# Two RMS norms of a hybrid trunk step: VectorE adds six squared tiles, TensorE sums three tiles instead of eight

## The chip, the core and the metric

The kernel runs on one core of a Trainium2 chip. The metric is the device time of one execution in microseconds (us). Three runs of the kernel before gave 1952.31 us as the median (1949.84 to 1952.99).

## The reference, cut to what matters

A two-layer trunk over 128 context and 512 latent tokens, 640 in all, with 1024 channels. Every sub-layer (mixer, feed-forward, attention and convolution, experts) starts with an RMS norm over the channels, a scale and a shift, and ends with a gated residual add:

```
def rms_norm(x, g):
    xf = x.astype(jnp.float32)
    y = xf * lax.rsqrt(jnp.mean(xf * xf, axis=-1, keepdims=True) + EPS)
    return (y * g.astype(jnp.float32)).astype(x.dtype)
...
        hp = modulate(rms_norm(xp, norm1[layer]), mp[0], mp[1])
...
        xp = xp + mp[2] * yp
...
        hp = modulate(rms_norm(xp, norm2[layer]), mp[3], mp[4])
```

With two layers there are four such norms, numbered 0 to 3. The change is to norm 2 (ahead of the second layer's mixer) and norm 3 (ahead of the experts).

## The kernel before

Activations lie transposed: `xT` holds 8 depth tiles (KT = 8) of 128 channels, each 640 tokens wide. A norm's mean over channels is then a sum over the 128 partitions and over the 8 tiles. ScalarE (ACT) squares a tile into one of four buffers of `tmp` (`square`). TensorE (PE) multiplies a matrix of ones with it, in two halves of 320 tokens, and accumulates all tiles in two PSUM banks (`norm_mm`). The operands are fp32, and the profile has two records for each such matmul. VectorE (DVE) then forms mean plus epsilon (`norm_rs`, writing `rs`), ACT the square root, VectorE the reciprocal.

All other large matmuls take fp32 numbers apart into a high and a low part and run three passes (`passes`). Weights arrive in a ring of four slots `raw`; ACT writes the high part (`split_hi`), VectorE the low part (`split_lo`), two items ahead of PE. VectorE's finished low part frees the slot for the next load by SyncE (SP).

The order of the work is written out by hand, one program for each engine, with semaphores between them: `n_sq` counts squares, `n_mm` counts tiles that PE has summed, `evac` counts emptied PSUM banks, `gemm_out` finished matmul groups.

Norm 2 runs inside the second half of the feed-forward stage (f = 1). PE does eight down projections (`ff2`, m = 0 to 7), each giving one depth tile of the residual. For each m VectorE adds the residual (`ff2_evac`), splits the weights of m + 2 and scales the tile for the next layer; at m = 0, 1, 2 it also runs `accumulate`, 16 multiply-adds for the conditioning matrix. ACT splits, squares and scales (`norm2_hi`). PE sums tile m - 2 behind projection m and has tiles 5, 6 and 7 left at the end. The projection into the next layer starts without `rs`; only its later half waits for it.

Norm 3 comes after the second layer's output projection: four pairs of depth tiles, c = 0 to 3, each a `gemm_pair` of two token halves h. `residual_pair` adds each pair to `xT`. ACT squares tiles when their pair is done, behind its split for pair 3. PE sums all eight tiles after the last pair (`norm_pe(3)`), and all that follows (routing, experts) needs `rs`.

Of the kernel before, what the change touches and what calls it, by code (L numbers as in the profile page):

```python
# [12 lines left out]
ALU = mybir.AluOpType  # L13
ACT = mybir.ActivationFunctionType
# [5 lines left out]
KT = D // P  # L20
TP, TS = 128, 512
T = TP + TS
TT = T // P
TH = T // 2
# [27 lines left out]
EIN, EOUT, FF, OIN, OOUT, MOE = 0, 6, 10, 50, 57, 61  # L52
# [64 lines left out]
def hybrid_trunk_step(nc, a):  # L117

    ctx = ExitStack()
    with ctx:  # L120
# [14 lines left out]
        xT = place("xT", [P, KT, T])  # L135
# [19 lines left out]
        ones = place("ones", [P, P])  # L155
# [6 lines left out]
        tmp = place("tmp", [P, 4, PADW])  # L162
# [135 lines left out]
        ps = ctx.enter_context(nc.psum_tensor("ps", [P, 8, 512], F32))  # L298
# [12 lines left out]
        evac = sem("evac")  # L311
# [17 lines left out]
        n_sq = sem("n_sq")  # L329
        n_mm = sem("n_mm")  # L330
# [270 lines left out]
        def mod_bank(q):  # L601

            return 2 + q % 2

        def norm_bank(i):

            return 2 if i in (1, 2) else 0
# [182 lines left out]
        def _(act):  # L790
# [70 lines left out]
            def square(i, k, ready):  # L861

                if k >= 4:
                    act.wait_ge(n_mm, KT * i + k - 3)
                act.wait_ge(*ready)
                act.activation(tmp[:, k % 4, 0:T], xT[:, k, :], ACT.Square).then_inc(n_sq, 1)

            def squares(i, ready):

                for k in range(KT):  # L870
                    square(i, k, ready(k))
# [57 lines left out]
            for n in range(2):  # L929
                for c in range(NC):  # L930
# [4 lines left out]
                    for kind, (dst, b) in enumerate(((rr, BR), (ii, BI))):  # L935
                        for (lo_t, hi_t, cond) in SEGS:
                            last = act.activation(dst[:, c, lo_t:hi_t], gate_in(it, kind, cond),
                                                  ACT.Sigmoid, bias=par[:, 1, b + it:b + it + 1])
# [166 lines left out]
            for c in range(NC):  # L1105
# [3 lines left out]
                for lo_t, hi_t, cond in SEGS:  # L1109
                    p0 = (0, GC_S - 15)[cond]  # L1110
                    last = act.activation(tmp[:, c % 2, lo_t:hi_t], vp[:, c, p0:p0 + hi_t - lo_t], ACT.Square)
# [14 lines left out]
            for c in range(4):  # L1126
                if c < 2:
                    split_hi(OOUT + c + 2)
            squares(3, lambda k: (evac, 2 * (OOUT + k // 2 + 1)))
            root(3)  # L1130
            for k in range(KT):
                act.wait_ge(n_t, k + 1)
                for lo_t, hi_t, cond in SEGS:
                    last = act.activation(hf[:, k, lo_t:hi_t], tmp[:, 2 + k % 2, lo_t:hi_t], ACT.Identity, bias=mod[:, 1, 24 + k, cond:cond + 1])
# [204 lines left out]
        def _(pe):  # L1339
# [111 lines left out]
            def norm_mm(i, k):  # L1451
                pe.wait_ge(n_sq, KT * i + k + 1)
                for h in range(2):
                    last = pe.matmul(ps[:, norm_bank(i) + h, 0:TH], ones[:, :], tmp[:, k % 4, h * TH:(h + 1) * TH],  # L1454
                                     start=k == 0, stop=k == KT - 1, skip_group_check=True)
                last.then_inc(n_mm, 1)

            def norm_pe(i):
                for k in range(KT):
                    norm_mm(i, k)  # L1460

            pe.wait_ge(mats_in, 16 * 3)
            pe.transpose(ps[:, 1, 0:2 * KT], crow[:, :], ident[0:2 * KT, 0:2 * KT]).then_inc(par_turned, 1)

            for g in range(10):
# [7 lines left out]
                for k in range(4):  # L1473
                    last = pe.transpose(ps[:, X_BANKS[g % 3], k * P:(k + 1) * P], xrows[:, t, (4 * q + k) * P:(4 * q + k + 1) * P], ident)
# [6 lines left out]
            for s in range(3):  # L1481
                last = pe.transpose(ps[:, 5, s * P:(s + 1) * P], prow[:, s, :], ident)
# [10 lines left out]
            for it in range(2 * NC):  # L1493
                n, c = it // NC, it % NC
# [3 lines left out]
                for kind in range(2):  # L1498
                    for lo_t, hi_t, cond in SEGS:
                        p0 = (0, UA_S - 2)[cond]  # L1500
                        last = pe.matmul(gate_in(it, kind, cond), wg[:, 8 * n + 4 * kind + c, :],
                                         xc[:, c, p0:p0 + hi_t - lo_t], start=True, stop=True)
# [8 lines left out]
            for g in range(NC):  # L1511
# [3 lines left out]
                for lo_t, hi_t, cond in SEGS:  # L1515
                    p0 = (UB_P, UB_S)[cond]
                    last = pe.matmul(ps[:, 4 * (g % 2) + cond, 0:hi_t - lo_t], wp[:, g, :], ub[:, g, p0:p0 + hi_t - lo_t],
                                     start=True, stop=True)
# [70 lines left out]
            for f in range(2):  # L1589
                n0, s0 = FF + N_ITEM * f, (JT + KT) * f  # L1590
                for q in range(JT + 1):
                    ff13(q, n0 + q, s0 + min(q, JT - 1), (n_lo, KT) if f == 0 and q == 0 else None)
                for m in range(KT):
                    ff2(m, n0 + N_UP + m, s0 + JT + m, 2 * JT * (f + 1), 2 * (n0 + JT - 1) if m < 2 else None)
                    if f and m >= 2:
                        norm_mm(2, m - 2)

            norm_mm(2, KT - 2)
            norm_mm(2, KT - 1)
            for c in range(7):  # L1600
                begin(OIN + c)
                gemm_pair(c, OIN + c, (n_lo, 2 * KT) if c == 0 else None, True, None, 3 if c == 0 else None)
# [3 lines left out]
            for i in range(5):  # L1606
                pe.wait_ge(o_sq, i + 1)
                for h in range(2):
                    last = pe.matmul(ps[0:10, 4 + h, 0:TH], hsel[:, i, 0:10], tmp[:, i % 2, h * TH:(h + 1) * TH],
                                     start=i == 0, stop=i == 4, skip_group_check=True)  # L1610
# [3 lines left out]
            for t in range(4):  # L1614
                last = pe.transpose(ps[:, 4, t * P:(t + 1) * P], vf[:, (t + 1) * P:(t + 2) * P], ident)
# [56 lines left out]
            for s in range(NH * TT + 7):  # L1672
                if s < NH * TT:
                    h, t = s // TT, s % TT
# [4 lines left out]
                    if t == 0:  # L1679
                        last = pe.matmul(ps[:, 2 * (s % 2), 0:P], q, kf[r, 0:P], start=True, stop=True)  # L1680
                    else:
# [4 lines left out]
                        for i in range(2):  # L1686
                            cols = slice(i * TH, (i + 1) * TH)
                            pe.matmul(ps[:, 2 * (s % 2) + i, 0:TH], q, k_high[e][:, cols], start=True, stop=False)
                            last = pe.matmul(ps[:, 2 * (s % 2) + i, 0:TH], q, k_low[e][:, cols], start=False, stop=True)
# [9 lines left out]
            for c in range(NC):  # L1699
                for lo_t, hi_t, cond in SEGS:  # L1700
                    p0 = (0, GC_S - 15)[cond]
                    last = pe.matmul(ps[:, cond, 0:hi_t - lo_t], ones[:, :], vp[:, c, p0:p0 + hi_t - lo_t],
                                     start=c == 0, stop=c == NC - 1, skip_group_check=True)
            last.then_inc(l_mean, 1)
            for c in range(NC):
                pe.wait_ge(l_sq, c + 1)
                for lo_t, hi_t, cond in SEGS:
                    last = pe.matmul(ps[:, 2 + cond, 0:hi_t - lo_t], ones[:, :], tmp[:, c % 2, lo_t:hi_t],
                                     start=c == 0, stop=c == NC - 1, skip_group_check=True)
# [12 lines left out]
                begin(OOUT + c)  # L1722
                gemm_pair(c, OOUT + c)
            pe.wait_ge(evac, 2 * (OOUT + 3))
            norm_pe(3)

            pe.wait_ge(wr_l, 1)
            for k in range(KT):
# [325 lines left out]
        def _(dve):  # L2054
# [8 lines left out]
            def split_lo(c, i=0, parts=WHOLE, which=(0, 1)):  # L2063

                n = c + 4 * i
                for h in which:
                    dve.wait_ge(hi_done, 2 * n + h + 1)
                    dve.tensor_tensor(lo[c % 2][:, parts[h]], raw[ring_of(c) % 4][:, parts[h]], hi[c % 2][:, parts[h]].bitcast(F32),  # L2068
                                      ALU.subtract).then_inc(lo_done, 1)
# [63 lines left out]
            def mod_gain(layer, part):  # L2133
# [4 lines left out]
                                                    scalar=1.0, in1=par[:, 0, g0:g0 + KT], op0=ALU.add, op1=ALU.mult)  # L2138
                last.then_inc(mod_set, 1)

            def norm_rs(i):
                dve.wait_ge(n_mm, KT * (i + 1))
                b = norm_bank(i)
                dve.tensor_scalar(rs[:, :].rearrange("p (h t) -> p h t", h=2), ps[:, b:b + 2, 0:TH], 1.0 / D, EPS,
                                  ALU.mult, ALU.add).then_inc(n_var, 1)
                dve.wait_ge(n_std, i + 1)
                dve.reciprocal(rs[:, :], rs[:, :]).then_inc(n_rs, 1)
                dve.wait_ge(n_rs, i + 1)
# [6 lines left out]
            def scaled_lo(i, layer, which, k):  # L2155

                dve.wait_ge(n_hi, KT * i + k + 1)
                for lo_t, hi_t, cond in SEGS:
                    last = dve.scalar_tensor_tensor(out=hl[:, k, lo_t:hi_t], in0=xT[:, k, lo_t:hi_t], scalar=amod[:, layer, which, k, cond:cond + 1],  # L2159
                                                    in1=hh[:, k, lo_t:hi_t].bitcast(F32), op0=ALU.mult, op1=ALU.subtract)  # L2160
                last.then_inc(n_lo, 1)
# [216 lines left out]
            def accumulate(s):  # L2378
                if s in FF_STEPS:
                    mod_acc_of(20 + FF_STEPS.index(s))  # L2380
# [9 lines left out]
            for f in range(2):  # L2390
                n0, s0 = FF + N_ITEM * f, (JT + KT) * f
                for j in range(10):
                    ff13_evac(n0 + j, j, f)
                    split_lo(n0 + j + 2, 0, WHOLE if j < 8 else PART)
                    if j == 9:
                        split_lo(n0 + N_UP, 0, DOWN)
                    accumulate(s0 + j)
                ff13_evac(n0 + JT - 1, JT - 1, f)
                split_lo(n0 + N_UP + 1, 0, DOWN)
                accumulate(s0 + JT - 1)  # L2400
                if f:
                    mod_gain(1, 0)
                for m in range(KT):
                    ff2_evac(n0 + N_UP + m, m, s0 + JT + m)
                    if f and m == KT - 1:
                        scaled_lo(2, 1, 0, m)
                    split_lo(n0 + N_UP + m + 2, 0, DOWN if m < KT - 2 else WHOLE)
                    if f and m < KT - 1:
                        if m == 0:
                            shift_lo(2, 1, 0)  # L2410
                        scaled_lo(2, 1, 0, m)
                    accumulate(s0 + JT + m)
            mod_gain(1, 1)
            norm_rs(2)
# [151 lines left out]
            for c in range(4):  # L2566
                residual_pair(c % 2, OOUT + c, c, 1)
                if c < 2:
                    split_lo(OOUT + c + 2)
            norm_rs(3)  # L2570

            def t_of(k):
# [527 lines left out]
```

## Time and profile before

| what | value |
|---|---|
| median of three runs | 1952.31 us |
| profiled execution, its time | 1952.96 us |
| its span | 1951.0 us |
| PE matmuls, busy | 1720.1 us, 88% |
| VectorE, busy | 1325.5 us, 68% |
| ScalarE, busy | 805.2 us, 41% |
| matmuls of the norms (L1454) | 128 records, 0.43 us each, 36.0 us busy |

The busy sum of a matmul group counts overlapping ends: records follow each other faster than one lasts. How far apart they start, and what stands still meanwhile, is read from a timeline. Shares are averages over stages; what a change is worth is read in its own stage.

### The profile page before, as it was taken

The numbers are of one execution on the slowest core, as the hardware profiler recorded it, in microseconds if no ns is written. First come the engines' busy times: TensorE is split into PE (matmuls) and PEld (weight loads), VectorE is DVE, ScalarE is ACT, GpSimd is POOL, SyncE is SP. The second block draws the span as 40 slices with busy tenths as digits, with TensorE's granted clock in tenths as the row PEclk, the third lists the DMA queues.
The fourth block names the chain that finished last, engine by engine and source line by source line (L and its number), as shares of the span: only waits on it lengthen the run. The fifth ranks groups of instructions, "written<-read, shape, count | busy, mean of one in ns | idle before, by whom it ended". The sixth has DMA issues, their size and how long they took to land.

```text
span 1951.0 us, 32732 instructions
## 1 busy us (share of the span) xinstructions
PE 1720.1 (88%) x11279; PEld 1573.2 (81%) x11280; DVE 1325.5 (68%) x2392; ACT 805.2 (41%) x1295; POOL 283.4 (15%) x280
## 2 busy tenths in 40 slices
PE   6896799999999999997377796599999999999992
PEld 4893599999999999994144494399999898999992
DVE  3778746658878885468887336545787788875446
ACT  3426343221122222323356526244764677654331
POOL 2001100000000000019950000100220122111012
PEclk9897899999999999997589997799999999999995
DMA  9443224437754352521000012145996999966334
GB/s 280 145 152 116 79 76 140 122 111 232 228 163 146 111 158 73 145 66 43 3 1 1 1 44 104 45 120 169 293 300 194 282 338 336 320 198 211 115 97 169
DMA packets 312659, 288.90 MB, mean 148 GB/s; under 512 B 20874, under 2 KB 301802, under 8 KB 312468
## 3 DMA queue, kind: packets, MB, share of 16 engines
q1 hardware_dynamic: 299012, 251.90, 41.8%
q0 software_dynamic: 12272, 34.23, 5.4%
q8 instruction: 86, 1.41, 0.3%
q14 instruction: 105, 0.86, 0.1%
q10 hardware_dynamic: 1184, 0.51, 0.1%
HBM read 263.38 MB, written 23.20 MB: 147 GB/s over the span
## 4 chain that ended last, share of the span: by engine, by line
PE 74%; DVE 12%; issue 5%; ACT 4%; DMA 3%; SPq 0%; POOL 0%; DVEq 0%; ACTq 0%; POOLq 0%
PE ps L1341 19%; PE ps L1343 18%; PE ps L1342 18%; PE ps L1346 6%; PE ps L1347 3%; PE ps L1454 2%; DMA raw<-in_moe_w_dram 2%; DVE vp L2435 1%; DVE lo L2068 1%; PE ps L1404 1%; ACT hi L827 1%; PE ps L1666 1%; DMA raw<-in_w_mod_dram 1%; DVE hot L2671 1%; PE ps L1654 1%
## 5 line engine op out<-in xcount | busy, mean ns | idle before, releaser
L827 ACT ACTIVATE hi<-raw 128x1024 fp32r<-128x1024 f32 (+3 forms) x442 | 395.9, 919 | 512.1 <-PE ps L1343 436.7
L2068 DVE TENSOR_TENSOR lo<-raw,hi 128x1024 fp32r<-128x1024 f32 (+3 forms) x442 | 458.5, 1057 | 176.7 <-ACT hi L827 170.3
L1341 PE MATMUL ps<-h_wide,hi 128*128 128x320 f32 (+2 forms) x1728 | 540.2, 313 | 10.3 <-DVE h_wide L2159 4.8
L1343 PE MATMUL ps<-h_wide,lo 128*128 128x320 f32 (+2 forms) x1728 | 535.5, 310 | 0.0
L1342 PE MATMUL ps<-h_wide,hi 128*128 128x320 f32 (+2 forms) x1728 | 535.5, 310 | 0.0
L1341 PEld LDWEIGHTS ps<-h_wide,hi 128*128 128x128 f32 x1728 | 328.3, 190 | 13.0 <-issue 10.7
L1342 PEld LDWEIGHTS ps<-h_wide,hi 128*128 128x128 f32 x1728 | 328.3, 190 | 0.4 <-issue 0.2
L1343 PEld LDWEIGHTS ps<-h_wide,lo 128*128 128x128 f32 x1728 | 328.1, 190 | 0.0
L1341 PE MATMUL ps<-g_both,hi 128*128 128x320 f32 (+1 forms) x528 | 164.8, 312 | 2.6 <-DVE g_both L2376 2.6
L1343 PE MATMUL ps<-g_both,lo 128*128 128x320 f32 (+1 forms) x528 | 161.9, 307 | 0.0
L1342 PE MATMUL ps<-g_both,hi 128*128 128x320 f32 (+1 forms) x528 | 161.8, 307 | 0.0
L2118 DVE SCALAR_TENSOR_TENSOR acc_ff<-raw,cs,acc_ff 128x256 f32<-128x256 f32 x392 | 157.6, 479 | 0.0
L991 ACT ACTIVATE tmp<-tmp,bias 128x128 f32<-128x128 f32 (+2 forms) x66 | 28.9, 469 | 217.2 <-DVE tmp L2361 217.1
L1341 PE MATMUL ps<-hi,h_wide 128*128 128x256 f32 x352 | 103.9, 295 | 6.2 <-DVE lo L2068 3.4
L1346 PE MATMUL ps<-h_wide,hi 128*128 128x448 f32 (+1 forms) x352 | 106.8, 369 | 1.0 <-DVE lo L2068 1.0
L1341 PEld LDWEIGHTS ps<-g_both,hi 128*128 128x128 f32 x528 | 99.4, 188 | 3.6 <-DVE g_both L2376 3.1
L2435 DVE SCALAR_TENSOR_TENSOR vp<-gp,par,vp 128x655 f32<-128x655 f32 x90 | 100.9, 1121 | 1.9
L1343 PE MATMUL ps<-hi,h_wide 128*128 128x256 f32 x352 | 100.2, 285 | 0.0
L1342 PE MATMUL ps<-lo,h_wide 128*128 128x256 f32 x352 | 100.0, 284 | 0.0
L1342 PEld LDWEIGHTS ps<-g_both,hi 128*128 128x128 f32 x528 | 99.4, 188 | 0.4
L1343 PEld LDWEIGHTS ps<-g_both,lo 128*128 128x128 f32 x528 | 99.3, 188 | 0.0
L1347 PE MATMUL ps<-h_wide,lo 128*128 128x224 f32 (+1 forms) x352 | 90.9, 258 | 0.0
(383 smaller groups left out, 2773.5 us busy)
## 6 DMA issues: line engine op xcount, KB each, us to landing
raw<-in_moe_w_dram SPq DMA_DIRECT2D x160, 512.0 KB, 5.9
raw<-in_w_mod_dram SPq DMA_DIRECT2D x96, 512.0 KB, 4.6
raw<-in_moe_w_dram SPq DMA_DIRECT2D x96, 384.0 KB, 4.0
raw<-in_ff_w_dram SPq DMA_DIRECT2D x40, 512.0 KB, 4.7
raw<-in_moe_w_dram SPq DMA_DIRECT2D x64, 256.0 KB, 3.6
y_rows<-zeros POOLq DMA_DIRECT2D x22, 512.0 KB, 4.5
raw<-in_ev_w_in_dram SPq DMA_DIRECT2D x12, 512.0 KB, 8.0
raw<-in_ff_w_dram SPq DMA_DIRECT2D x16, 384.0 KB, 3.8
```

The lines of the kernel that those rows point to most:

```text
L827: act.activation(hi[c % 2][:, parts[h]], raw[slot][:, parts[h]], ACT.Copy).then_inc(hi_done, 1)
L991: last = act.activation(part, part, ACT.Silu, bias=bias[:, 0, 0, cond:cond + 1])
L1341: pe.matmul(out, w_hi, v_hi, start=first, stop=False, skip_group_check=True)
L1342: pe.matmul(out, w_hi, v_lo, start=False, stop=False, skip_group_check=True)
L1343: return pe.matmul(out, w_lo, v_hi, start=False, stop=last, skip_group_check=True)
L1346: pe.matmul(ps[:, bank, 0:2 * width].rearrange("p (a c) -> p a c", a=2), w_hi, both, start=first, stop=False, skip_group_check=True)
L1347: return pe.matmul(ps[:, bank, 0:width], w_lo, both[:, 0], start=False, stop=last, skip_group_check=True)
L1404: last = pe.matmul(ps[:, bank, at:at + 2], acc_of(q)[:, c, i * P:(i + 1) * P], ones[:, 0:2], start=True, stop=True, skip_group_check=True)
L1454: last = pe.matmul(ps[:, norm_bank(i) + h, 0:TH], ones[:, :], tmp[:, k % 4, h * TH:(h + 1) * TH], start=k == 0, stop=k == KT - 1, skip_gro ...
L2068: dve.tensor_tensor(lo[c % 2][:, parts[h]], raw[ring_of(c) % 4][:, parts[h]], hi[c % 2][:, parts[h]].bitcast(F32), ALU.subtract).then_inc( ...
L2118: ins = dve.scalar_tensor_tensor(out=out, in0=w[:, k, :], scalar=cs[:, k, c:c + 1], in1=out, op0=ALU.mult, op1=ALU.add)
L2435: ins = dve.scalar_tensor_tensor(out=vp[:, c, 0:conv_w], in0=gp[:, c, j:j + conv_w], scalar=w, in1=vp[:, c, 0:conv_w], op0=ALU.mult, op1=A ...
```

## The change

A buffer plan `square_in` keeps buffer 0 of `tmp` for the sum and turns tiles 1 to 7 through buffers 1 to 3. VectorE's new `sum_squares` adds the squares of tiles 1 to 5 into that of tile 0, and counts each on `n_mm`. PE's new `norm_sum` multiplies ones with three tiles: the sum, tile 6 and tile 7. At norm 2 the adds stand behind VectorE's scaling at m = 2 to 6, and PE's tiles all stand behind the last projection. At norm 3 the adds stand behind pairs 0, 1 and 2 (one, two, two), and ACT squares tiles 6 and 7 in two token halves, as their residuals come.

```diff
+        def square_in(i, k):
+
+            if i < 2:
+                return tmp[:, k % 4, 0:T]
+            return tmp[:, 1 + (k - 1) % 3 if k else 0, 0:T]
...
-                act.activation(tmp[:, k % 4, 0:T], xT[:, k, :], ACT.Square).then_inc(n_sq, 1)
+                act.activation(square_in(i, k), xT[:, k, :], ACT.Square).then_inc(n_sq, 1)
...
-            squares(3, lambda k: (evac, 2 * (OOUT + k // 2 + 1)))
+            for k in range(KT - 2):
+                square(3, k, (evac, 2 * (OOUT + k // 2 + 1)))
+            act.wait_ge(n_mm, KT * 3 + 4)
+            for h in range(2):
+                act.wait_ge(evac, 2 * (OOUT + 3) + h + 1)
+                for k in range(KT - 2, KT):
+                    last = act.activation(square_in(3, k)[:, h * TH:(h + 1) * TH], xT[:, k, h * TH:(h + 1) * TH], ACT.Square)
+                    if h:
+                        last.then_inc(n_sq, 1)
...
+            def norm_sum(i):
+
+                for k in (0, KT - 2, KT - 1):
+                    if k:
+                        pe.wait_ge(n_sq, KT * i + k + 1)
+                    else:
+                        pe.wait_ge(n_mm, KT * i + KT - 3)
+                    for h in range(2):
+                        last = pe.matmul(ps[:, norm_bank(i) + h, 0:TH], ones[:, :], square_in(i, k)[:, h * TH:(h + 1) * TH],
+                                         start=k == 0, stop=k == KT - 1, skip_group_check=True)
+                    last.then_inc(n_mm, 1)
...
-                    if f and m >= 2:
-                        norm_mm(2, m - 2)
-
-            norm_mm(2, KT - 2)
-            norm_mm(2, KT - 1)
+
+            norm_sum(2)
...
-            norm_pe(3)
+            norm_sum(3)
...
+            def sum_squares(i, k):
+
+                dve.wait_ge(n_sq, KT * i + k + 1)
+                if k >= 2:
+                    dve.wait_ge(n_mm, KT * i + k - 1)
+                dve.tensor_tensor(square_in(i, 0), square_in(i, 0), square_in(i, k), ALU.add).then_inc(n_mm, 1)
...
+                    if f and 2 <= m <= KT - 2:
+                        sum_squares(2, m - 1)
                     accumulate(s0 + JT + m)
...
+                if c < 3:
+                    for k in (2 * c, 2 * c + 1):
+                        if k:
+                            sum_squares(3, k)
```

On TensorE, between down projections 2 and 3 of the second half, the kernel before has this (`g_both` is the gated hidden layer, `hi` and `lo` the weights' parts, `tmp` the squares, a row one matmul of 320 tokens):

```order
L1342 MATMUL ps<-g_both,hi_55 128x320
L1343 MATMUL ps<-g_both,lo_56 128x320
L1454 MATMUL ps<-tmp,ones 128x320 x2
L1341 MATMUL ps<-g_both,hi_57 128x320
L1342 MATMUL ps<-g_both,hi_57 128x320
```

and now, at the same place (lines are those of the new file):

```order
L1356 MATMUL ps<-g_both,hi_55 128x320
L1357 MATMUL ps<-g_both,lo_56 128x320
L1355 MATMUL ps<-g_both,hi_57 128x320
L1356 MATMUL ps<-g_both,hi_57 128x320
L1357 MATMUL ps<-g_both,lo_58 128x320
```

The norm tile has left this place, as it has behind projections 3 to 6. Behind the last projection six such matmuls stand in both kernels.

On VectorE, at projection 2 (m = 2), before, from the last residual of m = 2 to the first of m = 3 (`h_wide` is the scaled tile, `acc_ff` the conditioning sums):

```order
L2325 SCALAR_TENSOR_TENSOR xT<-ps,mod,xT 128x320 [waits chain]
L2068 TENSOR_TENSOR lo_56<-raw_52,hi_55 128x768 [waits hi_done]
L2068 TENSOR_TENSOR lo_56<-raw_52,hi_55 128x640 [waits hi_done]
L2159 SCALAR_TENSOR_TENSOR h_wide<-xT,amod,h_wide 128x128 [waits n_hi]
L2159 SCALAR_TENSOR_TENSOR h_wide<-xT,amod,h_wide 128x512
L2115 TENSOR_SCALAR acc_ff<-raw_53,cs 128x256 [waits slot_c0_in,mod_summed]
L2115 TENSOR_SCALAR acc_ff<-raw_53,cs 128x256
L2118 SCALAR_TENSOR_TENSOR acc_ff<-raw_53,cs,acc_ff 128x256 [waits mod_step] x6
L2118 SCALAR_TENSOR_TENSOR acc_ff<-raw_53,cs,acc_ff 128x256 [waits mod_step,slot_c1_in]
L2118 SCALAR_TENSOR_TENSOR acc_ff<-raw_53,cs,acc_ff 128x256 [waits mod_step] x7
L2325 SCALAR_TENSOR_TENSOR xT<-ps,mod,xT 128x128 [waits gemm_out]
```

and now:

```order
L2189 SCALAR_TENSOR_TENSOR h_wide<-xT,amod,h_wide 128x128 [waits n_hi]
L2189 SCALAR_TENSOR_TENSOR h_wide<-xT,amod,h_wide 128x512
L2169 TENSOR_TENSOR tmp<-tmp 128x640 [waits n_sq]
L2138 TENSOR_SCALAR acc_ff<-raw_53,cs 128x256 [waits slot_c0_in,mod_summed]
L2138 TENSOR_SCALAR acc_ff<-raw_53,cs 128x256
L2141 SCALAR_TENSOR_TENSOR acc_ff<-raw_53,cs,acc_ff 128x256 [waits mod_step] x6
```

The add of tile 1 stands between the scaling and the 16 multiply-adds, and so ahead of the next residual.

On VectorE at norm 3, before, from the low parts for pair 2 to pair 1's residuals and the low parts for pair 3:

```order
L2068 TENSOR_TENSOR lo_58<-raw_54,hi_57 128x1024 [waits hi_done] x2
L2325 SCALAR_TENSOR_TENSOR xT<-ps,mod,xT 128x128 [waits gemm_out]
L2325 SCALAR_TENSOR_TENSOR xT<-ps,mod,xT 128x192
L2325 SCALAR_TENSOR_TENSOR xT<-ps,mod,xT 128x128
L2325 SCALAR_TENSOR_TENSOR xT<-ps,mod,xT 128x192
L2325 SCALAR_TENSOR_TENSOR xT<-ps,mod,xT 128x320 [waits gemm_out]
L2325 SCALAR_TENSOR_TENSOR xT<-ps,mod,xT 128x320
L2068 TENSOR_TENSOR lo_56<-raw_51,hi_55 128x1024 [waits hi_done] x2
```

and now, from the same low parts on:

```order
L2091 TENSOR_TENSOR lo_58<-raw_54,hi_57 128x1024 [waits hi_done] x2
L2169 TENSOR_TENSOR tmp<-tmp 128x640 [waits n_sq]
L2355 SCALAR_TENSOR_TENSOR xT<-ps,mod,xT 128x128 [waits gemm_out]
L2355 SCALAR_TENSOR_TENSOR xT<-ps,mod,xT 128x192
L2355 SCALAR_TENSOR_TENSOR xT<-ps,mod,xT 128x128
L2355 SCALAR_TENSOR_TENSOR xT<-ps,mod,xT 128x192
L2355 SCALAR_TENSOR_TENSOR xT<-ps,mod,xT 128x320 [waits gemm_out]
L2355 SCALAR_TENSOR_TENSOR xT<-ps,mod,xT 128x320
L2091 TENSOR_TENSOR lo_56<-raw_51,hi_55 128x1024 [waits hi_done] x2
L2169 TENSOR_TENSOR tmp<-tmp 128x640 [waits n_mm,n_sq] x2
```

The first add, which waits for a square, stands ahead of pair 1's residuals and of pair 3's low parts.

## Rows read from the trace of the kernel before

**Rows 1.** The page: its chain by engine and by line.
```profile
PE 74%; DVE 12%; issue 5%; ACT 4%; DMA 3%; SPq 0%; POOL 0%; DVEq 0%; ACTq 0%; POOLq 0%
PE ps L1341 19%; PE ps L1343 18%; PE ps L1342 18%; PE ps L1346 6%; PE ps L1347 3%; PE ps L1454 2%; DMA raw<-in_moe_w_dram 2%; DVE vp L2435 1%; DVE lo L2068 1%; PE ps L1404 1%; ACT hi L827 1%; PE ps L1666 1%; DMA raw<-in_w_mod_dram 1%; DVE hot L2671 1%; PE ps L1654 1%
```

**Rows 2.** Busy time by stretch: from:to, length, engines, PEclk, DMA share, GB/s.
```profile
720.00:740.00 20.00, 20.00 (x139) 19.68 (x137) 19.70 (x50) 6.24 (x10) 0.00 (x0) 1.00 0.56 162
...
760.00:780.00 20.00, 20.00 (x131) 19.37 (x131) 6.46 (x13) 4.51 (x8) 0.00 (x0) 1.00 0.00 1
```

**Rows 3.** All waits of PE, 690 to 830 us: total, times, longest.
```profile
PE ps L1341 <- DVE g_both L2376: 1.5, 1, 1.5
```

**Rows 4.** Pieces of the chain, 690 to 830 us: start, length, what.
```profile
733.71 1.08 PE ps L1454 x4
...
789.28 3.23 PE ps L1454 x12
```

**Rows 5.** ScalarE's timeline: start, length, what, idle time before and its releaser.
```profile
723.23 1.48 ACT L827 ACTIVATE hi<-raw 128x768 fp32r<-128x768 f32 x2 [6.10 <-PE ps L1343]
...
733.81 1.47 ACT L827 ACTIVATE hi<-raw 128x768 fp32r<-128x768 f32 x2 [6.58 <-PE ps L1343]
...
745.46 1.48 ACT L827 ACTIVATE hi<-raw 128x768 fp32r<-128x768 f32 x2 [8.12 <-PE ps L1343]
```

**Rows 6.** PE's timeline at norm 3.
```profile
1170.35 8.77 PE L1454 MATMUL ps<-tmp,ones 128*128 128x320 f32 x32
1188.81 0.43 PE L1341 MATMUL ps<-h_wide,wr_hi 128*8 128x320 f32 x1 [9.69 <-DVE h_wide L2584]
```

**Rows 7.** VectorE's timeline at norm 3.
```profile
1136.47 2.36 DVE L2068 TENSOR_TENSOR lo<-raw,hi 128x1024 fp32r<-128x1024 f32 x2
...
1143.54 2.36 DVE L2068 TENSOR_TENSOR lo<-raw,hi 128x1024 fp32r<-128x1024 f32 x2
...
1156.47 1.01 DVE L2325 SCALAR_TENSOR_TENSOR xT<-ps,mod,xT 128x320 f32<-128x320 f32 x2 [5.78 <-PE ps L1343]
1163.51 1.26 DVE L2325 SCALAR_TENSOR_TENSOR xT<-ps,mod,xT 128x128 f32<-128x128 f32 x4 [6.03 <-PE ps L1343]
1170.55 1.01 DVE L2325 SCALAR_TENSOR_TENSOR xT<-ps,mod,xT 128x320 f32<-128x320 f32 x2 [5.78 <-PE ps L1343]
1179.16 0.82 DVE L2144 TENSOR_SCALAR rs<-ps 128x640 f32<-128x640 f32 x1 [7.60 <-PE ps L1454]
```

**Rows 8.** Groups by form, VectorE and ScalarE: count, busy us, mean ns, idle before.
```profile
L2310 DVE TENSOR_TENSOR yf<-yf,ii 128x640 f32<-128x640 f32 x4 | 3.3, 820 | 0.0
...
L995 ACT ACTIVATE g_both<-tmp 128x320 fp32r<-128x320 f32 x44 | 20.6, 472 | 13.3 <-DVE tmp L2370 13.3
```

**Rows 9.** VectorE's timeline at m = 2 to 4.
```profile
738.30 0.61 DVE L2115 TENSOR_SCALAR acc_ff<-raw,cs 128x256 f32<-128x256 f32 x2
...
744.37 0.68 DVE L2325 SCALAR_TENSOR_TENSOR xT<-ps,mod,xT 128x128 f32<-128x128 f32 x2
...
751.32 0.68 DVE L2325 SCALAR_TENSOR_TENSOR xT<-ps,mod,xT 128x128 f32<-128x128 f32 x2 [1.80 <-PE ps L1343]
757.06 0.23 DVE L2130 TENSOR_TENSOR mod<-ps,par 128x2 f32<-128x2 f32 x2 [5.06 <-PE ps L1343]
```

**Rows 10.** ScalarE's timeline at norm 3.
```profile
1142.45 2.01 ACT L827 ACTIVATE hi<-raw 128x1024 fp32r<-128x1024 f32 x2 [5.06 <-PE ps L1343]
1144.36 2.60 ACT L866 ACTIVATE tmp<-xT 128x640 f32<-128x640 f32 x4
...
1175.61 1.28 ACT L875 ACT_TABLE_LOAD   x1
```

**Rows 11.** Waits of the DMA queue, 1100 to 1260 us.
```profile
SPq L627 <- DVE lo L2068: 302.7, 8, 239.4
```

**Rows 12.** PE alone by stretch: from:to, length, busy, PEclk, DMA share, GB/s.
```profile
1178.00:1180.00 2.00, 1.12 (x5) 1.00 0.00 0
1180.00:1182.00 2.00, 0.00 (x0) 0.79 0.00 0
```

## The prediction

> **What bounds the kernel now.** I read the page first. The span is 1951.0 us, and the chain of work that ended last lies on TensorE (PE) for 74% of it, so a microsecond taken from PE is worth a microsecond wherever that chain stands on PE [rows 1]. Then the two places that the change touches, each by its own stretch.
>
> Norm 2 lies in the second half of the feed-forward (FF) stage. From 720 to 780 us PE is busy for all of each 20 us piece at a granted clock of 1.00, which is the 2.4 GHz level, while VectorE is busy 19.7 us in the first piece and 6.5 us in the last [rows 2]. In the whole stretch of 690 to 830 us PE waits once, for 1.5 us, and long before the norm tiles [rows 3]. So this stage is as long as its matmuls. The chain's pieces hold the norm tiles themselves: one of 1.08 us between two down projections, and three at the end, in 3.23 us [rows 4]. A check that they cost what they show: ScalarE starts its split when a down projection is done, at 723.23, 733.81 and 745.46 us. The second step has one norm tile more than the first, and 11.65 - 10.58 = 1.07 us is the difference [rows 5].
>
> Norm 3 follows the last output projection. PE starts on its eight tiles at 1170.35 us and needs 8.77 us (32 records, since each fp32 matmul leaves two; 0.274 us a record). Nothing else runs on PE until 1188.81, 9.69 us after the last tile [rows 6]. VectorE starts `rs` at 1179.16, right behind the last tile [rows 7]. This stretch is in the chain, from end to end.
>
> **The change part by part.** The sum is made against the profiled execution, 1952.96 us, of which 1951.0 is the span and 1.96 lies around it. It stands 0.65 above the median of 1952.31.
>
> Norm 2, removed: eight tiles become three, so five tiles go. PE now has after the last down projection the same six matmuls as before (the sum, then tiles 6 and 7, where tiles 5, 6 and 7 stood), and the five tiles between down projections are gone. 5 x 1.08 = 5.4 us off PE.
>
> Norm 2, added: five VectorE adds of 128x640. The nearest row is an in-place f32 add of that very shape, 0.82 us [rows 8], so 4.1 us in all. What hides them: VectorE's idle time before the next residual. Tightest is the first one, at m = 2, since 16 multiply-adds for the conditioning matrix stand behind it. In the trace they run from 738.30 to 744.37 and VectorE goes straight on to the next residual [rows 9]. With the add in front they end at about 745.2, while PE, one tile earlier, is done with projection 3 at about 744.3. Its residuals, under 2 us with the small bias adds between them, end before 747. Who waits for that: projection 5, which writes the same banks and starts near 754.9 (two steps of 10.6 us after 733.7). That is 7 us of cover or more, so I cost it at nothing. The partial products behind the add are wanted by PE in the second half of projection 4, near 749; they are ready at 745.2. From m = 4 VectorE idles 1.80 and 5.06 us in a step [rows 9], and the other adds go into that. No add waits long for its square: it takes tile m - 1, squared one step earlier. If this cover were gone the price would be at most the adds themselves, 4.1 us. A gain beyond the 5.4 has no source, as the tail after projection 7 is the same.
>
> Norm 3, removed and added. PE still may start its first tile, now the sum, at 1170.35 if the five adds are done. The last two adds follow pair 2's residuals, which start at 1156.47 and take 1.01 [rows 7]: two squares of 0.65 (2.60 for four [rows 10]) and two adds bring them to about 1160.5, 10 us early. So the sum's four records run to 1171.43. Then tiles 6 and 7 need the last residuals, which end at 1170.55 + 1.01 = 1171.56 [rows 7]. ScalarE has squared the first halves by then (their residuals start at 1163.51). A second half of 128x320 is some 0.47 us by the nearest row [rows 8]. With a handover of 0.1 on either side (an estimate; PE to VectorE took 0.04 at 1179.12), PE gets tile 6 at about 1172.25. The square of tile 7 is ready 0.45 later, before PE wants it. Eight records at 0.274 are 2.19: the end is 1174.45, against 1179.12. That is 4.7 us, and I take 4.6. Bounds: without any wait PE needs 12 records, 3.3 us, and saves 5.5; with squares at the price of whole tiles (0.74) and handovers of 0.3 the end is 1175.1 and 4.0 are saved. Late next is ScalarE's table load, which must come between the last square and the square root: 1.28 us from 1172.6 ends at 1173.9, still ahead of `rs`.
>
> The new wait at norm 3 is the part to distrust. VectorE's first add stands behind the split of pair 0, which ends at 1136.47 + 2.36 = 1138.83 [rows 7], and waits for the square of tile 1. ScalarE computes that after its split for pair 3, which starts at 1142.45 when PE is through with pair 1; squares start at 1144.36 [rows 10], and two end at 1145.7. So VectorE stands for 7 us, with pair 1's residuals and pair 3's low parts queued behind it: add to 1146.6, residuals (1.26 + 1.01) to 1148.9, low parts (2.36) to 1151.2, where they ended at 1145.9. PE wants both when pair 3 starts, as pair 2 ends, at 1156.4. So 5.2 us of cover are left, and the cost is nothing. The expert weights behind these low parts are requested 5 us later; the DMA queue waits there for hundreds of microseconds in total [rows 11], far ahead of need.
>
> Sum: 5.4 + 4.6 = 10.0. 1952.96 - 10.0 = 1943.0 by the profiled execution, 1942.3 by the median; I say 1942.6.
>
> **The clock.** PE's granted clock is 1.00 until 1180 and 0.79 on average over the next 2 us, so it fell to the lower level, 1.2 GHz, at about 1181.2, 2 us after PE's last tile [rows 12]. The pause that I expect inside norm 3 is 0.8 us, shorter than that, so the sum keeps the upper level. The Trainium skill (TensorE: Matmul & The Clock Gate, Part 1: The HAM clock gate) has it that idleness halves the clock, judged at instants that run free of the kernel, so the fall may come sooner after a pause in one run than in another. By this rule tiles 6 and 7 could run at half speed, 8 x 0.27 = 2.2 us more, and the sum would be 7.8; no row before the change has such a pause to show it.
>
> **The rivals.**
> First, only half arrives. Either VectorE becomes the bound in the FF stage and the adds show in full there (5.4 - 4.1 = 1.3 left, total 5.9, 1946.7), or the end of norm 3 is held by squares and a lower clock (4.0 - 2.2 = 1.8, total 7.2, 1945.4). For it: VectorE is busy 19.7 of 20 us around m = 2. Against it: from m = 3 on it has half its time free.
> Second, it is given back: the expert stage waits for weights that come no earlier, and the time stays at 1952. For it: the chain has 2% on expert weights [rows 1]. Against it: each load waits for a slot that VectorE frees [rows 11], so the stream starts earlier together with the work.
> Third, slower: VectorE's stand before pair 1 at norm 3 runs past its cover. Each microsecond beyond 5.2 holds PE at the start of pair 3, and from 5.2 + 10.0 = 15.2 us on the kernel is slower than before. That would need the first square 15 us later than ScalarE's present row; with 20 us more it ends at 1957. Nothing in the rows points to that.
>
> **How the numbers follow.** Forecast 0.83, first rival 0.08, second 0.06, third 0.03. About 0.2% (3.9 us) is what a measurement of this kernel can tell from no change; the three runs before lie 3.15 apart. The forecast's own spread is 1941.4 to 1944.4 by the bounds, and 1.6 more on each side for the runs' spread: 1939.8 to 1946.0. Reaching to the first rival I set 1939.5 to 1947.0. Faster than 1948.4: 0.91; within 0.2%: 0.06; slower: 0.03.
>
> **What would show it.** Right: 40 matmul records fewer with `ones`, none of them between down projections; PE still without waits from 720 to 785 us, and norm 2's last tile some 5.4 us earlier against the start of that stage; VectorE's first add at norm 3 with an idle time of about 7 us in front of it, and no PE wait at the start of pair 3; from PE's last output matmul to `rs` 4.1 us instead of 8.8, with a PE idle of under 1 us behind the sum. Wrong: a PE wait on a low part or on banks after m = 3, a clock below 1.00 in the last two tiles, or a gap between norm 3 and the end that grew by what the norms gave.

## The result, and the profile after

The changed kernel took 1938.34 us (median of 4 runs, 1938.07 to 1939.67) where the kernel before, in the same comparison, took 1952.65: a ratio of 0.9929, interval 0.9916 to 0.9941. That is 14 us faster. The forecast was 1942.6, with a range that ended at 1939.5, so the direction was right and the time fell 1.2 us outside the range, on the fast side. The profiled execution took 1939.67 us, its span 1937.8.

Of the page of the changed kernel, the busy line and the chain by engine, which answer to [rows 1]:

```profile
PE 1704.5 (88%) x11239; PEld 1560.4 (81%) x11240; DVE 1332.5 (69%) x2402; ACT 805.0 (42%) x1297; POOL 284.7 (15%) x280
...
PE 75%; DVE 12%; issue 5%; ACT 5%; DMA 3%; DVEq 0%; POOL 0%; SPq 0%; ACTq 0%; POOLq 0%
```

PE has 40 matmul records fewer (11279 before) and VectorE its ten adds more. In the FF stage, ScalarE's splits, which answer to [rows 5] (start, length, what, idle time and releaser), and the last tiles in the chain, which answer to [rows 4]:

```profile
723.13 1.48 ACT L833 ACTIVATE hi<-raw 128x768 fp32r<-128x768 f32 x2 [7.46 <-PE ps L1357]
...
733.71 1.48 ACT L833 ACTIVATE hi<-raw 128x768 fp32r<-128x768 f32 x2 [7.57 <-PE ps L1357]
...
744.28 1.47 ACT L833 ACTIVATE hi<-raw 128x768 fp32r<-128x768 f32 x2 [7.57 <-PE ps L1357]
```
```profile
783.80 3.23 PE ps L1484 x12
```

The second step, 11.65 us before, is now 10.57, like the first. From 733.71 to the last tiles 50.09 us pass, before 55.47 (733.81 to 789.28): 5.38 us less. VectorE at m = 2 to 4, which answers to [rows 9]:

```profile
737.68 0.81 DVE L2169 TENSOR_TENSOR tmp<-tmp 128x640 f32<-128x640 f32 x1
738.41 0.61 DVE L2138 TENSOR_SCALAR acc_ff<-raw,cs 128x256 f32<-128x256 f32 x2
...
744.49 0.66 DVE L2355 SCALAR_TENSOR_TENSOR xT<-ps,mod,xT 128x128 f32<-128x128 f32 x2
...
749.24 0.67 DVE L2355 SCALAR_TENSOR_TENSOR xT<-ps,mod,xT 128x128 f32<-128x128 f32 x2
754.79 0.23 DVE L2153 TENSOR_TENSOR mod<-ps,par 128x2 f32<-128x2 f32 x2 [4.88 <-PE ps L1357]
```

The adds are there, 0.82 each, and VectorE still waits 4.88 us for PE in step 4. Norm 3 on VectorE, which answers to [rows 7], then ScalarE [rows 10], then PE [rows 6]:

```profile
1134.08 2.36 DVE L2091 TENSOR_TENSOR lo<-raw,hi 128x1024 fp32r<-128x1024 f32 x2
1143.35 0.82 DVE L2169 TENSOR_TENSOR tmp<-tmp 128x640 f32<-128x640 f32 x1 [6.91 <-ACT tmp L872]
1144.09 2.17 DVE L2355 SCALAR_TENSOR_TENSOR xT<-ps,mod,xT 128x128 f32<-128x128 f32 x6
1146.18 2.35 DVE L2091 TENSOR_TENSOR lo<-raw,hi 128x1024 fp32r<-128x1024 f32 x2
...
1168.15 1.01 DVE L2355 SCALAR_TENSOR_TENSOR xT<-ps,mod,xT 128x320 f32<-128x320 f32 x2 [5.78 <-PE ps L1357]
1172.18 0.82 DVE L2174 TENSOR_SCALAR rs<-ps 128x640 f32<-128x640 f32 x1 [3.01 <-PE ps L1484]
```
```profile
1169.20 0.83 ACT L1141 ACTIVATE tmp<-xT 128x320 f32<-128x320 f32 x2 [5.90 <-DVE xT L2355]
1170.04 1.28 ACT L881 ACT_TABLE_LOAD   x1
```
```profile
1167.95 1.24 PE L1484 MATMUL ps<-tmp,ones 128*128 128x320 f32 x4
1169.72 2.42 PE L1484 MATMUL ps<-tmp,ones 128*128 128x320 f32 x8 [0.53 <-ACT tmp L1141]
1181.83 0.43 PE L1355 MATMUL ps<-h_wide,wr_hi 128*8 128x320 f32 x1 [9.69 <-DVE h_wide L2620]
```

VectorE stands 6.91 us before its first add, PE waits 0.53 us for the half squares, and `rs` starts 4.03 us behind the start of the last residual, before 8.61 (1170.55 to 1179.16): 4.58 us less. So both norms gave what the sum said, 5.4 and 4.6. The trace also says where the rest lies: norm 3 begins only 2.4 us earlier than before (1168.15 against 1170.55), so 3 us of norm 2's gain are missing by then, and 6 us more come behind norm 3. Neither place was touched. The 3 us go in the attention stage of the second layer (windows of PE, before and after: from:to, length, busy, granted clock, DMA share, GB/s):

```profile
959.71:1107.48 147.77, 109.46 (x422) 0.87 0.01 1
```
```profile
954.43:1105.08 150.65, 111.34 (x422) 0.86 0.01 1
```

The 6 us are 2.2 between norm 3's `rs` and the first gather of token rows for the experts (70.55 before, 68.36 after) and 4.0 from there to the end.

### The profile page after: what moved, and what is told of

The parts are those of the page before. It is cut to its first block, busy times and chain, and to the rows that moved or that the text cites. A ratio compares the mean times of both kernels' runs of the same rounds, so it can differ in the third digit from the quotient of the medians.

```text
span 1937.8 us, 32671 instructions
## 1 busy us (share of the span) xinstructions
PE 1704.5 (88%) x11239; PEld 1560.4 (81%) x11240; DVE 1332.5 (69%) x2402; ACT 805.0 (42%) x1297; POOL 284.7 (15%) x280
## 4 chain that ended last, share of the span: by engine, by line
PE 75%; DVE 12%; issue 5%; ACT 5%; DMA 3%; DVEq 0%; POOL 0%; SPq 0%; ACTq 0%; POOLq 0%
PE ps L1355 19%; PE ps L1356 19%; PE ps L1357 19%; PE ps L1360 6%; PE ps L1361 3%; DVE vp L2467 1%; DVE lo L2091 1%; PE ps L1418 1%; PE ps L1689 1%; ACT hi L833 1%; DMA raw<-in_moe_w_dram 1%; PE ps L1468 1%; DVE hot L2707 1%; DMA xrows<-in_x_sample_dram 1%; PE ps L1677 1%
```

## The experiments

Theory A: the norms give about 10 us; the other 4 are stretches in which TensorE ran at its lower clock level and which fell, in this comparison, more often on the kernel before. Theory B: they are a lasting effect of the change on later stages. In all traces the same stretches are measured between the same instructions (us, from the windows view; the down projections begin at ScalarE's first `h_wide` row of that stage; "among experts" is the time that PE ran at the lower level, half speed, from 30 to 640 us behind the first gather, worked out as twice the missing share of the clock in 10 us pieces):

| kernel | down projections to norm 2's rs | last residual to norm 3's rs | first gather to the end | half speed among experts |
|---|---|---|---|---|
| before | 80.85 | 8.61 | 701.29 | 20.4 |
| after | 75.59 | 4.03 | 697.26 | 6.8 |
| after, second trace | 75.62 | 4.02 | 697.19 | 6.8 |
| after, third trace | 75.62 | 4.03 | 696.55 | 6.6 |
| norm 2 only | 75.62 | 8.61 | 700.96 | 17.0 |
| norm 3 only | 80.98 | 4.02 | 700.49 | 13.6 |
| PE time put back | 80.84 | 8.62 | 696.97 | 6.8 |
| adds doubled | 75.62 | 4.03 | 701.00 | 17.0 |
| whole squares | 75.61 | 4.35 | 701.40 | 17.0 |
| longer stand | 75.48 | 4.02 | 698.64 | 10.4 |
| PE kept busy | 75.62 | 4.02 | 700.59 | 10.2 |
| two tiles | 75.62 | 3.23 | 701.50 | 17.0 |

**The changed kernel again, twice.**

> The changed kernel as it is, for a second sample. Theory A (the two norms give 5.5 + 4.6 = 10.1 us, and the other 4 us of the first comparison are stretches at the lower TensorE clock that fell by chance in other places of later stages): 1938 to 1945 from run to run, median about 1941. Theory B (the other 4 us are a lasting effect of the change): median 1938.3, all runs within 1.5 us of it, and again fewer half-speed stretches among the experts than in the kernel before.

> The changed kernel once more, for the size of its gain. Theory A: a median of 1940 to 1942, 9.5 to 10.5 us under the kernel before, single runs from 1936 to 1945; in the trace 75.6 us from the down projections to norm 2's rs and 4.0 from the last residual to norm 3's rs, whatever the other stretches are. Theory B: 14 us under the kernel before.

Measured: 1940.45 us (6 runs, 1937.54 to 1943.75) against 1950.67 for the kernel before (29 runs, 1945.42 to 1955.59), ratio 0.9953 (0.9934 to 0.9971); then 1942.68 (6 runs) against 1952.88 (11 runs), 0.9943 (0.9930 to 0.9956). By these ratios the gain is 9.2 and 11.1 us; the medians lie 10.2 us apart both times. The second median, 1942.68, is above the 1940 to 1942 that was expected, as the kernel before ran higher there too. The kernel before spreads over 10 us by itself. The touched stretches repeat to 0.03 us in the three traces of the changed kernel (over kernels with the same norm 2 they differ by up to 0.14). One sign of theory B did come: in all three traces the changed kernel has the short expert stage, where the one trace of the kernel before has the long one.

**One norm at a time.** The first keeps the changed norm 2 and goes back to `norm_pe(3)`, the second the reverse (only PE's lines are shown; VectorE's adds and ScalarE's half squares of that norm go back too):

```diff
-            norm_sum(3)
+            norm_pe(3)
```
```diff
-            norm_sum(2)
+                    if f and m >= 2:
+                        norm_mm(2, m - 2)
```

> Norm 2 as changed, norm 3 as before. Theory A: 5.5 us faster than before (1947.1). Theory B: if the lasting effect hangs on norm 2, 8 to 10 us faster (1943 to 1944.5); if on norm 3, 5.5. In the trace both expect norm 2's last tile 5.4 us earlier against the start of the down projections.

> Norm 3 as changed, norm 2 as before. Theory A: 4.6 us faster than before (1948.0). Theory B: if the lasting effect hangs on norm 3, about 9 us faster (1943.7); if on norm 2, 4.6. In the trace both expect 4.1 to 4.2 us from the last output matmul to the start of rs.

Measured: 1946.60 us (12 runs), ratio 0.9978 (0.9964 to 0.9991), 4.3 us; and 1948.23 (12 runs), 0.9986 (0.9973 to 0.9999), 2.7 us. In whole times the intervals are wide, 1.8 to 7.0 us and 0.2 to 5.3: they hold the 5.5 and 4.6 of theory A, and not the 8 to 10 and 9 of theory B. In the traces each has its own stretch shortened, by 5.2 and 4.6 us, and the other as before. Neither carries a surplus, which speaks against theory B.

**TensorE's time put back.**

```diff
+                    if f and 2 <= m < 7:
+                        for h in range(2):
+                            pe.matmul(ps[:, h, 0:TH], ones[:, :], g_hi[:, 0, h * TH:(h + 1) * TH].bitcast(F32), start=True, stop=True, ...)
...
+            for k in range(5):
+                for h in range(2):
+                    pe.matmul(ps[:, 2 + h, 0:TH], ones[:, :], hh[:, k, h * TH:(h + 1) * TH].bitcast(F32), start=True, stop=True, ...)
             norm_sum(3)
```

> The changed kernel, with TensorE's time put back: ten fp32 matmuls by ones, of unused result, behind down projections 2 to 6, and ten ahead of norm 3's three tiles; VectorE's adds and ScalarE's half squares stay. Theory A and theory B where the effect hangs on TensorE's time: the time of the kernel before, within 1 us (5.4 us back at norm 2, 4.6 at norm 3). Theory B where it hangs on the adds or on the changed order of VectorE and ScalarE: 4 us faster than before.

Measured: 1948.78 us (12 runs), ratio 0.9996 (0.9983 to 1.0009): no difference from the kernel before, within about 3 us. Both stretches are back, 80.84 and 8.62 (windows of PE: norm 2 of the kernel before, of the changed one and of this one, then norm 3 of this one):

```profile
714.17:795.02 80.85, 80.85 (x534) 1.00 0.34 99
```
```profile
713.94:789.53 75.59, 75.59 (x514) 1.00 0.36 105
```
```profile
712.38:793.22 80.84, 80.84 (x534) 1.00 0.34 100
1170.93:1179.55 8.62, 8.58 (x32) 1.00 0.12 38
```

In these two stretches the gain is TensorE's time; the adds and the half squares cost nothing there that can be measured. This trace also ran only 6.8 us at half speed among the experts, and its stretch there is as short as the changed kernel's, 696.97: a short expert stage does not hang on the time taken from TensorE. This kernel keeps the adds and the half squares, but they do not suffice for it either: the traces of adds doubled, PE kept busy and two tiles have both and took 700.6 to 701.5 us there.

**What half speed does.** The rows below are windows of PE, from the first gather to the end (from:to, length, busy, granted clock, DMA share, GB/s): the kernel before, the changed one, and the one with norm 2 only.

```profile
1249.71:1951.00 701.29, 631.48 (x4516) 0.94 0.69 220
```
```profile
1240.54:1937.80 697.26, 626.08 (x4516) 0.96 0.70 221
```
```profile
1248.04:1949.00 700.96, 630.98 (x4516) 0.95 0.69 220
```

The DMA share is the same within 0.01 and the clock differs. How it comes about shows in one piece of PE's timeline, the same matmuls of one expert, in the kernel before and in the changed one:

```profile
1520.38 0.66 PE L1984 MATMUL ps<-mats,tmp 128*128 128x128 f32 x4 [2.21 <-DVE tmp L2848]
1521.42 0.38 PE L1341 MATMUL ps<-hi,h_wide 128*128 128x256 f32 x1 [0.38 <-DVE lo L2068]
...
1522.35 0.29 PE L1342 MATMUL ps<-lo,h_wide 128*128 128x256 f32 x1
1522.47 0.38 PE L1343 MATMUL ps<-hi,h_wide 128*128 128x256 f32 x1
1522.65 0.41 PE L1341 MATMUL ps<-hi,h_wide 128*128 128x256 f32 x1
...
1525.63 0.41 PE L1343 MATMUL ps<-hi,h_wide 128*128 128x256 f32 x1
1525.85 0.31 PE L1341 MATMUL ps<-hi,h_wide 128*128 128x256 f32 x1
1526.00 0.28 PE L1342 MATMUL ps<-lo,h_wide 128*128 128x256 f32 x1
```
```profile
1512.15 0.65 PE L2007 MATMUL ps<-mats,tmp 128*128 128x128 f32 x4 [2.21 <-DVE tmp L2884]
1513.29 0.38 PE L1355 MATMUL ps<-hi,h_wide 128*128 128x256 f32 x1 [0.49 <-DVE lo L2091]
...
1514.20 0.28 PE L1356 MATMUL ps<-lo,h_wide 128*128 128x256 f32 x1
1514.33 0.28 PE L1357 MATMUL ps<-hi,h_wide 128*128 128x256 f32 x1
1514.45 0.28 PE L1355 MATMUL ps<-hi,h_wide 128*128 128x256 f32 x1
```

Behind a pause of 2.21 us for VectorE's `tmp` and a short one for a low part of the weights (0.38 and 0.49 us) both begin at 0.12 us a matmul. In the kernel before they go over to 0.21 at 1522.5 and back at 1526: 16 matmuls at nearly double the distance, some 1.4 us. The lead of the changed kernel, taken at ScalarE's splits, goes from 8.2 to 9.7 us across just this piece. Three more places where the clock of the kernel before falls, or stays down longer than in the changed one (near 1660, 1750 and 1780 us), bring it to 13.1. Half speed is not all of it: of the two traces with 10 us in the table one has 698.64 us and the other 700.59.

**Doubled adds, whole squares, a longer stand.** Three changes to the cover, each decided by its stretch:

```diff
+                dve.tensor_tensor(rs[:, :], square_in(i, k), square_in(i, k), ALU.add)
                 dve.tensor_tensor(square_in(i, 0), square_in(i, 0), square_in(i, k), ALU.add).then_inc(n_mm, 1)
```
```diff
-            for h in range(2):
-                act.wait_ge(evac, 2 * (OOUT + 3) + h + 1)
+            act.wait_ge(evac, 2 * (OOUT + 4))
...
+                act.activation(square_in(3, k), xT[:, k, :], ACT.Square).then_inc(n_sq, 1)
```
```diff
                             sum_squares(3, k)
+                    if c == 0:
+                        for _ in range(2):
+                            link(dve.reciprocal(rs[:, :], rs[:, :]))
```

> The changed kernel with an extra add of the same shape (into rs, which is free there) ahead of each of VectorE's ten adds, so their cost counts twice. The forecast's step (the adds lie in VectorE's idle time): the stretch from the start of the down projections to norm 2's rs stays at 75.6 us, and the one from the last residual to norm 3's rs at 4.0. The rival (VectorE bounds the stage): the first stretch grows by up to 4.1 us.

> The changed kernel, with tiles 6 and 7 at norm 3 squared whole after the last residual instead of in two halves. By the forecast's working the half square of 0.47 us becomes 0.74 in front of tile 6: the stretch from the last residual to norm 3's rs grows from 4.0 to 4.3 us. If that wait were not on ScalarE it would stay at 4.0.

> The changed kernel with two extra reciprocals of 128x640 (4.15 us each) on VectorE behind the first add at norm 3, so that pair 1's residuals and pair 3's low parts come 8.3 us later still. The forecast's step (5.2 us of cover are left there): PE waits at the start of pair 3, for about 3.1 us, and the stretch from the layer norm's mean to the last residual grows from 63.07 to about 66.2. If the cover is much larger it stays at 63.1; if there is none, it grows by 8.3.

Each was run once (1943.31, 1947.09 and 1942.04 us in all), so only the stretches are read. Doubled adds: 75.62 and 4.03, unchanged, so another 4.1 us of adds would fit. Whole squares: 4.35 us instead of 4.02, with this PE row (idle 0.85 instead of 0.53):

```profile
1172.32 2.42 PE L1481 MATMUL ps<-tmp,ones 128*128 128x320 f32 x8 [0.85 <-ACT tmp L1140]
```

The longer stand: from the layer norm's mean to the last residual 66.71 us instead of 63.07, 3.6 more where 3.1 were expected. VectorE's rows, and PE's one wait on a low part:

```profile
1139.70 0.82 DVE L2169 TENSOR_TENSOR tmp<-tmp 128x640 f32<-128x640 f32 x1 [6.91 <-ACT tmp L872]
1140.45 8.33 DVE L2608 RECIPROCAL rs<-rs 128x640 f32<-128x640 f32 x2
1148.81 2.18 DVE L2355 SCALAR_TENSOR_TENSOR xT<-ps,mod,xT 128x128 f32<-128x128 f32 x6
1150.91 2.35 DVE L2091 TENSOR_TENSOR lo<-raw,hi 128x1024 fp32r<-128x1024 f32 x2
```
```profile
PE ps L1355 <- DVE lo L2091: 1.8, 1, 1.8
```

PE waited only 1.8 us, so the cover was 8.3 - 1.8 = 6.5 us, not 5.2: pair 3 starts on the first half of its low parts, and I had counted both. The other 1.8 us fit the clock, which was 0.97 in this stretch instead of 1.00 (about 4 us at half speed, which cost half as much), after PE's pause.

**TensorE kept busy behind norm 3.**

```diff
+            for k in range(7):
+                for h in range(2):
+                    pe.matmul(ps[:, 2 + h, 0:TH], ones[:, :], xT[:, k % 4, h * TH:(h + 1) * TH], start=True, stop=True, ...)
             pe.wait_ge(wr_l, 1)
```

> The changed kernel with fourteen fp32 matmuls by ones of unused result (7.5 us) in TensorE's idle time of 9.7 us behind norm 3. If half-speed stretches of TensorE are what the run-to-run spread is made of: the half-speed time from norm 3's rs to the first gather falls from 27 us to about 14 to 17, and that stretch shortens from 68.4 to about 63 to 65 us, the whole by as much within its spread. If the half-speed time is only a companion of the spread and not its cause: the stretch keeps its 68.4 us, or grows if the extra matmuls are in the way.

Measured: 1943.02 us (6 runs), 0.9945 of the kernel before (0.9926 to 0.9963), like the changed kernel. From norm 3's `rs` to the first gather, the changed kernel and this one:

```profile
1172.18:1240.54 68.36, 40.01 (x253) 0.80 0.25 86
```
```profile
1175.68:1244.11 68.43, 46.94 (x281) 0.85 0.25 86
```

The clock rose from 0.80 to 0.85 (half-speed time 27 to 20 us), and the stretch kept its length. My expectation failed: from 1185 to 1200 us ScalarE is busy 14.4 of 15 us and PE 9.5, so the higher clock gains nothing there, and from 1200 to 1210, where PE is busy 8.6 of 10 us, the clock was down again (0.58 and 0.74 in the two halves; 0.50 and 0.81 at the same place of the changed kernel). So in this stretch half speed is not paid for where another engine sets the pace; as the dip at 1200 us stayed, the run does not show what removing that one is worth.

**A version with two tiles.**

```diff
-                for k in (0, KT - 2, KT - 1):
+                for k in (0, KT - 1):
...
+            for k, h, seen in ((0, 0, 0), (0, 1, 0), (6, 0, 31), (7, 0, 0), (6, 1, 32), (7, 1, 33)):
...
+                    if f and m == KT - 1:
+                        sum_squares(2, KT - 2)
```

> A version meant to beat both: at norm 2 VectorE also adds tile 6 (ahead of the last residual), so TensorE sums two tiles; at norm 3 TensorE sums the first halves of tiles 6 and 7 while ScalarE squares the second halves, so four records instead of eight are left behind the last square. Expected from the rows of the changed kernel: the stretch from the down projections to norm 2's rs 74.5 us (one tile of 1.08 less than 75.6), from the last residual to norm 3's rs 3.0 to 3.2 (four records of 0.27 less than 4.02), so about 2 us less in all: a median of 1938 to 1939 where the changed kernel has 1940.5. If half of norm 3's tail is a handover that stays, 3.5. The whole time is known to 1 us at best, so the stretches decide.

Measured: 1942.89 us (5 runs), where 1938 to 1939 was expected, 0.9940 of the kernel before (0.9927 to 0.9953); the changed kernel beside it 1942.68. Norm 3's stretch is 3.23 us, about as expected. Norm 2's stayed at 75.62. PE's tail has a new wait of 0.40 us for the square of tile 7, and `rs` follows VectorE's own low parts (PE, then VectorE):

```profile
789.11 1.34 PE L1484 MATMUL ps<-tmp,ones 128*128 128x320 f32 x4 [0.40 <-ACT tmp L872]
```
```profile
790.95 2.36 DVE L2097 TENSOR_TENSOR lo<-raw,hi 128x1024 fp32r<-128x1024 f32 x2
...
793.38 0.82 DVE L2180 TENSOR_SCALAR rs<-ps 128x640 f32<-128x640 f32 x1
```

That is not new: `rs` starts 5.70 us behind the last residual in the kernel before (789.32 to 795.02), in the changed one (783.83 to 789.53) and here (787.68 to 793.38), and 2.5 us or more after PE's last norm tile. The expectation took the tail's tiles for the bound of that stretch, and they never were; what the five tiles between the projections gave came through the last residual. PE itself is done with its tail 0.4 us earlier than in the changed kernel (72.7 instead of 73.1 us from the stretch's start). So 0.8 us are shown at norm 3, 0.4 on PE at norm 2, and no gain in the whole time; it is not shown to beat the changed kernel.

## Why the prediction was wrong, point by point

- Norm 2, five tiles off PE: 5.4 forecast, 5.38 measured at the last tile, 5.26 at `rs`. The adds under cover: right, also when doubled.
- Norm 3: 4.6 forecast, 4.58 measured, with its half squares (0.33 us when made whole, 0.27 forecast).
- The stand before pair 1: 7 us forecast, 6.91 measured, hidden; its cover was 6.5 us rather than 5.2.
- The rivals: VectorE never became the bound, nothing was given back for good, and PE's clock stayed at 1.00 in the last tiles of every trace. The reason given for that clock, a pause of 0.8 us against the 2 us after which it fell, was not safe, and "no row before the change has such a pause" overlooked one: in the trace of the kernel before the clock fell at 1522.5 us behind pauses of 2.21 and 0.38 us.
- The step that failed is the last one, the range: "1.6 more on each side for the runs' spread". It took the spread from three runs, 3.15 us apart, and put the stages that the change does not touch at nothing, where between the first two traces they moved by +2.9 (attention), -2.2 and -4.0 us (behind norm 3). The 53 runs of the kernel before in all comparisons lie between 1945.42 and 1956.61, 11.2 us apart, with a standard deviation of 2.8 (the 29 of one comparison alone are 10.2 apart); the 16 of the changed kernel lie between 1937.46 and 1943.75, with 2.4. In the same runs the time goes with the mean granted clock: over 49 runs of the kernel before the correlation is -0.86, about 1.2 us for each 0.001 of clock. That is a correlation of whole runs; that half speed costs time is shown in the rows above, that it is the whole spread is not. The bounds of the parts are a small matter beside it: they give 1941.4 to 1943.6, and no sum of the prediction gives its 1944.4.
- The forecast of 1942.6 lies inside what the changed kernel does; the first four runs of it sat at the low end, and those of before a little above their middle, so the 14 us were no property of the change. Why all four sat low is not shown: of the twelve later runs only four lie as low, so four of four would be rare by chance (an estimate, one in 80 if runs are independent), and their mean clock, 0.9368 against 0.9361, accounts for 0.8 of the 2.7 us.
- What stays open: the three later comparisons ran on three different chips, and where the changed kernel is in a comparison its mean lies 13.6 (the first), 10.2 and 11.4 us below that of the kernel before; pooled, 1940.6 and 1951.8, 11.2 us apart with a standard error of 0.7, where the touched stretches give 9.8 to 10.0. Without the first comparison, which raised the question, it is 10.5 with a standard error of 0.8. Whether the difference of about one microsecond is chance or a small lasting effect these runs don't decide, nor whether the short expert stage in three traces out of three of the changed kernel is chance. Theory B's 4 us are excluded: two repeats gave 9.2 and 11.1 (upper ends 12.9 and 13.7), and the single norms 4.3 and 2.7.

## What to carry to other kernels

Sum a norm's squares on an engine that idles, and leave TensorE only the tiles that come last: where its matmuls are the bound, each fp32 tile taken off was worth its full 1.08 us. Check first that the tiles are what the next step waits for: norm 2's `rs` stood behind VectorE's low parts, and a tile taken from the tail did not bring it forward. Judge a gain of half a per cent by the stretch that was touched, which here repeated to hundredths of a microsecond between the same two instructions, and not by the whole time, until its spread over many runs is known. A wait put into an in-order queue is free as long as what stands behind it has slack; read that slack from the start of its consumer.

## What the runs showed of the hardware

The whole time of one core's program moved by up to 11 us from run to run. In twelve traces the expert stage took 696.6 to 697.3 us where PE ran 6.6 to 6.8 us at the lower level there, 698.6 and 700.6 with 10, and 700.5 to 701.5 with 13.6 to 20.4. Each dip among the experts begins inside a pause of 1.9 to 3.5 us in which PE waits for VectorE, or up to 2.1 us behind it, and which pauses have one changes from run to run of the same code: the pause of 3.45 us that ends 501 us behind the first gather has one in two of the three traces of the changed kernel. Another stage shows the same in its length: the attention stage of the changed kernel took 150.65, 147.21 and 150.43 us in three traces, with 42, 35 and 42 us at half speed.
